# First attention's scores in pairs of heads, and two feed-forward tiles that share six chunks

## The edit

The scores of units u and u + 1 are issued together at even u, with one wait for both. In `ffn1`, TensorE computes chunks 0 to 5 of tile 0, then chunks 0 to 5 of tile 1, then the last two chunks of tile 0, the statistic, and the last two of tile 1. Panels 12, 13 and 14 have their seven-block low words on VectorE and not on GpSimd, and panel 14 is converted behind the last chunk of the norm and not ahead of it.

```diff
-BY_VECTOR = [*range(FIRST["ffn1"] // PER_PANEL + PARTS, SPLIT1)]
+BY_VECTOR = [*range(FIRST["ffn1"] // PER_PANEL, SPLIT1)]
...
-                if u >= 2:
-                    pe.wait_ge(read, u - 1)
-                else:
-                    pe.wait_ge(rooted, 3 + u)
+
+                if u % 2 == 0:
+                    pe.wait_ge(*((read, u) if u else (rooted, 4)))
...
-                if u < UNITS:
+                if u < UNITS and u % 2 == 0:
                     scores1(u)
+                    scores1(u + 1)
...
+            def hidden_steps(f, chunks):
                 n = TILE["ffn1"] + f
+                if chunks[0] == 0:
+                    open_tile(n)
+                for e in range(2):
+                    for i in chunks:
+                        if f == 0:
+                            pe.wait_ge(h_lo, i + 1)
+                        ins = split_step(ps[:, BANK_OF[n] + e, :], FIRST["ffn1"] + 2 * KC * f + e * KC, h1s[:, i, :, :], i,
+                                         i == 0, i == KC - 1)
+                if chunks[-1] == KC - 1:
+                    ins.then_inc(mm_done, 1)
+            early, late = [*range(KC - 2)], [KC - 2, KC - 1]
+            hidden_steps(0, early)
+            hidden_steps(1, early)
+            hidden_steps(0, late)
+            norm_stat("norm2", WIN)
+            hidden_steps(1, late)
+            for f in range(2, FC):
+                hidden_steps(f, early + late)
...
-                if m < KC:
+                if m < KC - 1:
                     prepare(TILE["out1"] + m)
+            prepare(TILE["out1"] + KC - 1)
```

More of the change, by code:

```diff
@@ L849, in _ @@
             split_tiles("out1", mix1, {}, list(made_by), 3)
-            for f in range(FC):
+            def hidden_steps(f, chunks):
                 n = TILE["ffn1"] + f
[L852 to L861, removed]
+                if chunks[0] == 0:
[16 more added lines that the diff above has]
+                hidden_steps(f, early + late)
             split_tiles("down1", g1, {i: (g_ready, i + 1) for i in range(FC)})
```

## What the kernel has to compute

```python
h = rms_norm(x, norm1_g)
q, k, v, u = split(h @ w_in)                     # 8 heads of 64; u is pooled
q, k = rms_norm(q, q_norm_g), rms_norm(k, k_norm_g)
a = neighbourhood_attention(q, k, v, rpb)        # softmax(q k^T * scale + bias) v
p = multiscale_pool(u, w_pool, pool_scale)
x = x + concatenate([a, p]) @ w_out              # "out1", 8 tiles of 128 features
h2 = rms_norm(x, norm2_g)
x = x + (silu(h2 @ w_gate) * (h2 @ w_up)) @ w_down   # "ffn1", 22 tiles; "down1"
```

## Where the time went without the edit

| | before |
| --- | --- |
| median of 3 runs | 485.21 us (484.01 to 485.47) |
| profiled execution, its own time | 484.67 us |
| its span on the slowest core | 482.5 us (cores 479.6 to 482.5) |
| PE busy | 451.2 us, 94% |
| DVE / ACT / POOL busy | 271.2 / 219.0 / 49.8 us |
| PE, longest waits | w_lo 10.1 us, x (L1630) 5.9 us |
| PE clock, 140 to 145, 145 to 150, 150 to 155, 155 to 160 us | 1.00, 0.61, 0.71, 1.00 |
| low word of seven blocks (128x896) | 2348 ns mean on POOL, 1.09 us on DVE at 159.42 us |

### Profiler output for the unedited kernel

The page is one execution under the profiler, slowest core; times in us unless marked ns, Lnnn a source line. Parts: engine busy times, 40 slices in busy tenths (PEclk is TensorE's granted clock), DMA queues, the critical chain, the costliest instruction groups (busy, mean ns, idle before and its releaser), DMA issues.

```text
span 482.5 us, 7242 instructions; the slowest of 8 cores (479.6 to 482.5 us)
## 1 busy us (share of the span) xinstructions
PE 451.2 (94%) x2826; PEld 310.2 (64%) x2826; DVE 271.2 (56%) x527; ACT 219.0 (45%) x425; POOL 49.8 (10%) x42
## 2 busy tenths in 40 slices
PE   1997889999968999999999999999999999999994
PEld 1876756677868999999999999722332322222431
DVE  2587865578597988888885655301443213333320
ACT  3679643466565776666763544300442023111210
POOL 0322420057543000000000000000000000000000
PEclk9998999999997999999999999999999999999999
DMA  7986340252499969766665476699999999999930
GB/s 193 345 258 215 103 160 0 58 173 89 133 314 319 352 215 350 277 204 237 236 211 217 137 259 231 207 330 336 342 344 346 345 341 323 339 342 341 332 131 22
DMA packets 18093, 117.11 MB, mean 243 GB/s; under 512 B 2439, under 2 KB 3017, under 8 KB 4681
## 3 DMA queue, kind: packets, MB, share of 16 engines
q1 hardware_dynamic: 18061, 116.66, 71.5%
HBM read 116.39 MB, written 0.26 MB: 242 GB/s over the span
## 4 chain that ended last, share of the span: by engine, by line
PE 80%; DVE 6%; ACT 6%; issue 3%; DMA 3%; SPq 1%; DVEq 0%; ACTq 0%
PE ps L612 24%; PE ps L889 17%; PE ps L613 11%; PE ps L893 9%; PE ps L693 4%; PE ps L1097 4%; DMA ring<-weights 3%; ACT w_hi L1132 3%; PE ps L771 2%; PE ps L897 2%; DVE w_lo L1453 1%; DVE x L1630 1%; PE ps L794 1%; DVE sum_sq L1436 1%; PE ps L780 1%
## 5 line engine op out<-in xcount | busy, mean ns | idle before, releaser
L612 PE MATMUL ps<-h1s,w_hi 128*128 128x388 f32 x352 | 104.7, 369 | 5.9 <-DVE x L1630 5.9
L613 PE MATMUL ps<-h1s,w_lo 128*128 128x194 f32 x352 | 90.0, 256 | 0.0
L612 PEld LDWEIGHTS ps<-h1s,w_hi 128*128 128x128 f32 x352 | 67.7, 192 | 6.2 <-DVE x L1630 6.2
L613 PEld LDWEIGHTS ps<-h1s,w_lo 128*128 128x128 f32 x352 | 68.9, 196 | 0.0
L1132 ACT ACTIVATE w_hi<-ring 128x896 fp32r<-128x896 f32 (+2 forms) x50 | 50.9, 1042 | 2.0 <-DMA ring<-weights 1.9
L612 PE MATMUL ps<-g,w_hi 128*128 128x388 f32 x176 | 50.9, 362 | 0.0
L1453 DVE TENSOR_TENSOR w_lo<-ring,w_hi 128x1152 fp32r<-128x1152 f32 (+2 forms) x37 | 46.3, 1260 | 6.0 <-ACT w_hi L1132 5.7
L1453 DVE TENSOR_TENSOR w_lo<-late_ring,w_hi 128x1152 fp32r<-128x1152 f32 (+1 forms) x38 | 46.1, 1226 | 1.2 <-ACT w_hi L1132 1.2
L613 PE MATMUL ps<-g,w_lo 128*128 128x194 f32 x176 | 44.3, 252 | 0.0
L1132 ACT ACTIVATE w_hi<-late_ring 128x1152 fp32r<-128x1152 f32 (+1 forms) x40 | 41.2, 1050 | 0.0
L537 POOL TENSOR_TENSOR w_lo<-ring,w_hi 128x896 fp32r<-128x896 f32 x13 | 30.5, 2348 | 91.0 <-ACT w_hi L1132 90.9
(11 more groups left out here) (245 smaller groups left out, 763.7 us busy)
## 6 DMA issues: line engine op xcount, KB each, us to landing
late_ring<-weights SPq DMA_DIRECT2D x40, 1024.0 KB, 10.9
ring<-weights SPq DMA_DIRECT2D x36, 1024.0 KB, 8.0
more_ring<-weights SPq DMA_DIRECT2D x23, 1024.0 KB, 21.6
last_slot<-weights SPq DMA_DIRECT2D x3, 1024.0 KB, 22.6
xk<-x_keys SPq DMA_DIRECT2D x3, 512.0 KB, 10.0
quad_tok<-quad_bias SPq DMA_DIRECT2D x1, 1536.0 KB, 10.7
bias<-rel_bias SPq DMA_DIRECT2D x1, 1470.0 KB
bias_late<-rel_bias SPq DMA_DIRECT2D x1, 882.0 KB
```

The lines of the kernel that those rows point to most:

```text
L612: pe.matmul(out[:, 0:2 * n], w_hi[:, slot, c], x, start=start, stop=False)
L613: return pe.matmul(out[:, 0:n], w_lo[:, slot, c], x[:, 0, :], start=False, stop=stop)
```

## Expected

TensorE was taken to set the pace in the first attention, VectorE between output projection and feed-forward. From 485.2 us, minus 4.4 (pairs) and 0.9 (conversions), plus 1.5 (new waiting), came 481.4 us, range 478.8 to 484.3.

## On the chip

Faster: a run takes 0.84% less time than it did.

The changed kernel takes 480.34 us (median; 479.76 to 481.08), the kernel before on the same chip 485.2 us (484.01 to 485.47). The ratio is 0.9916, with a 95% interval from 0.9898 to 0.9934: faster, by 0.8%. The forecast was 481.4 us, between 478.8 and 484.3.

A forecast was written before the change was run, and what follows sets the result against it.

The forecast's parts named there:

- One step besides: First attention: VectorE and ScalarE have slack there, so the pairs' gain of 4.4 us should reach the end.
- The size of that term: Scores in the first attention: eight pairs with partly overlapping row halves save 0.55 us a pair, 4.4 us.
- the change of shape: Scores: if the second score simply follows, only this is saved, about 0.27 us a pair, 2.2 us in all.
- The conversions: Ahead of the feed-forward: two 1.54 us stalls go, two conversions of about 1.05 us come onto VectorE, 0.9 us gained.
- The new wait: Feed-forward: tile 2 waits about 1.5 us for tile 0's banks; sharing gains nothing, so with the conversions 0.6 us lost.
- The forecast's rival: Row halves do not overlap, a later engine takes back the gain, tile 0's banks' wait drops TensorE's clock: 486.5 us; slower 0.06.

## Looking back

### Why the forecast of the time held, and which terms did not

The forecast was a gain of 3.8 us, and the medians differ by 4.9 us (the ratio of 0.9916 is 4.1 us, its interval 3.2 to 4.9 us). Four terms make it up; two held, one was too small and one was missing. One step besides, that nothing would take back a part of the attention's gain, failed.

**The main cause is that the second score of a pair costs TensorE nothing, as it runs on the other 64 rows of the array at the same time.** One unit's scores occupied TensorE 0.81 us; a pair on both halves of the rows occupies it 0.82 us, and a pair put on the same 64 rows lasts 1.53 us instead of 0.89. With the pairs alone the kernel took 479.55 us where it had taken 485, and with the whole change but pairs on the same rows 483.15 us. The Trainium skill says under "TensorE: Matmul & The Clock Gate", Part 3 on packing small matmuls, that where K is below 128 several matmuls can run concurrently in parts of the array; the 0.89 us on distinct rows against 1.53 us on the same rows agrees.

**The size of that term was wrong.** The forecast took 0.55 us a pair, 4.4 us, since the trace before showed overlap for halves by columns only. By the traces, from the start of the last product ahead of a score to the start of the first one behind it, 1.14 us passed with one unit and 1.14 us with a pair. A product ahead of another of its own shape takes 0.235 us, so each unit added 0.905 us and each pair saves as much: 7.2 us in eight. Of that 0.905 us, 0.255 us is the change of shape (two units on the same rows add 1.555 us, two apart 1.81), as the forecast had it at 0.27, and 0.65 us is the overlap. Over the whole attention TensorE's time outside its waits fell by 7.7 us (core 0 before against core 1 after): 12 of the 16 units' scores had stood behind transposes, 6 of the pairs do now, and from a transpose's start to that of the next instruction 0.18 us pass ahead of a score and 0.03 us ahead of another product.

**Not all of it reached the end of the attention.** The forecast held that it would, as VectorE and ScalarE had slack; that step failed, and 5.9 us of the 7.7 arrived. The products with v (the softmax's probabilities times the values) waited 2.3 us for transposed probabilities where they had waited 0.9 us, 1.4 us given back. VectorE had no slack left there: it was busy for 12.7 of the 13 us ahead of the end of that wait on all eight cores, and for 11.3 before. The wait ended 45.3 us after the first score on every core, whether it had lasted 2.0 or 2.3 us, so TensorE's own pace no longer set that moment. The timeline of the changed kernel's core 0 shows what lay ahead of it:

```profile
104.32 2.14 POOL L537 TENSOR_TENSOR w_lo<-ring,w_hi 128x896 fp32r<-128x896 f32 x1
...
104.92 2.77 DVE L1464 TENSOR_TENSOR w_lo<-ring,w_hi 128x1152 fp32r<-128x1152 f32 x1
...
107.60 0.55 DVE L1586 CUSTOM_DVE_ANT_0 probs<-ps,bias_late 98x384 f32<-98x384 f32 x1
...
109.34 2.01 PE L793 MATMUL ps<-pt,v 128*64 128x96 f32 x19 [2.30 <-ACT pt L1274]
```

A conversion on VectorE that takes 1.36 us elsewhere meets GpSimd's conversion and takes 2.77 us, and the softmax of the last units of the group starts behind it. Such a meeting is not new, though. In the kernel before (core 5) the same conversion of GpSimd met a multiplication by VectorE, which took 2.21 us where others of its shape take 0.62; but VectorE had stood idle for 1.33 us just ahead of it, waiting for a score:

```profile
108.45 0.55 DVE L1575 CUSTOM_DVE_ANT_0 probs<-ps,bias_late 96x384 f32<-96x384 f32 x1 [1.33 <-PE ps L771]
...
109.02 2.10 POOL L537 TENSOR_TENSOR w_lo<-ring,w_hi 128x896 fp32r<-128x896 f32 x1
109.12 2.21 DVE L1585 TENSOR_SCALAR probs<-probs,inv_sum 96x384 f32<-96x384 f32 x1
```

So the meeting lengthens VectorE's row of work in both kernels, and what is new is that this row has no idle time left. This is read from the traces; a kernel without the meeting was not tried.

The longer wait had a second price that the forecast did not have. At its end or shortly behind it TensorE's granted clock fell to 0.50 on six of the eight cores (core 0: at 109.0 us, back at 1.00 at 112.4), and these took 1.1 us more for attention and out1 than the two cores whose clock stayed at 1.00: 0.8 us in the mean of all cores, half of it in each stage. The attention's account is then 7.7 us less a wait of 1.4 and a clock of 0.4, 5.9 us. Why two cores with the same wait kept their clock is open.

**The conversions held.** Two stalls of 1.54 us against two conversions of about 1.05 us were to bring 0.9 us. The wait ahead of the feed-forward fell from 5.95 to 4.89 us, the addition took 0.36 us and no longer 1.90, and attention and out1 together took 75.7 us with the conversions on VectorE and 76.7 us with only the pairs, 1.0 us, on cores whose clock stayed up there (76.48 and 77.40 us in the mean of all; one of the cores with only the pairs took 77.1, with a wait more). Out1 by itself shows only 0.6 us, as a part of the fall of the clock lies in it. The Trainium skill's "SBUF — State Buffer", in its section on the two separate sides, has VectorE's operations with two SBUF inputs and GpSimd's share a pair of ports that is locked for a whole instruction; the addition of 1.90 us that ended just behind GpSimd's conversion before the change (at 141.28 against 141.05 us) agrees.

**The new wait held.** Sharing tiles 0 and 1 was said to gain nothing and to cost 1.5 us, because tile 2 needs tile 0's banks and these come free only behind the norm's root, reciprocal and first addition. The wait was 1.39 us on all cores, and it was gone in the kernel without sharing, where no wait for a late chunk took its place. That kernel, which also keeps the older order in the later tiles, took 478.41 us, against 480.34. The forecast's rival had this wait drop TensorE's clock again; it did not: on every core the clock stood at 1.00 from before that wait until 473 us or later.

**The missing term is the order inside tiles 2 to 21.** The forecast priced the loop as if only tiles 0 and 1 had changed; but the new loop also runs eight chunks of the gate and then eight of the up weights, where six, six, two and two had alternated between two PSUM banks. A step takes 0.2925 us in that order and 0.2904 or 0.2888 us in the older one, and with the older order in these tiles alone the feed-forward was 1.0 us shorter (105.83 against 106.83 us). The other 0.8 us lie between that kernel and the one without sharing (105.00 us): sharing costs the wait of 1.4 us, and 0.6 us less is lost to the low clock. Behind the idle stretch ahead of the feed-forward the clock was 0.50 (core 0 of the changed kernel: 139.7 to 146.5 us), and a step took 0.54 us and not 0.29. Before the clock rose, 7 to 11 steps passed in the changed kernel, 2.1 us lost in the mean of 8 cores, and 10 to 12 without sharing, 2.7 us. That sharing is what spared this is not shown: the kernel before, which shares nothing, lost 2.3 us with 6 to 12 steps. This difference also covers the last 0.25 us of the 2.1 (105.00 us without sharing, 104.75 before).

The sum by stages: 5.9 and 0.6 us gained, 2.1 us lost, 4.5 us in all; the first score began 0.5 us later in the profiled run of the changed kernel, ahead of anything changed. The attention gave 1.5 us more than forecast, as a larger saving outweighed the wait and the clock, and the order took 1.0 us that the forecast did not have; that these errors have opposite signs, so that the time lay near the forecast, was luck.

### What to carry to other kernels

Two products with 64 contracted rows each are worth putting side by side when one reads the lower and the other the upper partitions: the second one is then free, here 0.65 us each, and it spares a change of shape, here 0.26 us. When one engine gets faster, look whether the others have idle time up to the end of the stage, and not on its average: here VectorE's ran out in the last 13 us, and the wait that came of it cost the clock as well. Before tiles are interleaved to cover a wait, look whether that wait is there, and which later tile takes the banks of those that now end later. When a loop is rewritten to allow a special case, keep the order of the common case, or price it as a change of its own.

### What was not expected of the hardware

Steps that alternate oftener between two PSUM banks were a little faster, and not slower: 0.2904 or 0.2888 us a step with four stretches per tile (six, six, two, two), 0.2925 us with two stretches of eight, over 320 steps and on all 8 cores. Which of the two values the older order takes changed from core to core, and what in the order makes the difference is open; the new order changes the bank, the place of the weights and the chunk at once.
